# Order of the first stage: x in natural order and ahead of the own tile's weights, with early half products

### Which function is being tuned?

```python
def hybrid_mixer(h, w_in, gdn_conv_w, ...):
    (gq, gk, gv, gz, ga, gb, nq, nkv, ngate, sq, sk, sv, merge_logits) = split(h @ w_in)
    y_a = gated_deltanet(gq, gk, gv, gz, ga, gb, ...)   # silu(causal_depthwise_conv(q, k, v)) first
    y_b = native_sparse_attention(nq, nkv, ngate, ...)
    y_c = stick_breaking_attention(sq, sk, sv)
    merged = sum(sigmoid(merge_logits)[b] * (y[b] @ w_br[b]) for b in range(3))
    return merged @ w_out

for l in range(DEPTH):                                  # DEPTH is 1, x is 1 x 1024 x 1024 float32
    x = x + rms_norm(hybrid_mixer(rms_norm(x, g_mix_pre), ...), g_mix_post)
    x = x + rms_norm(squared_relu_mlp(rms_norm(x, g_ff_pre), w_ff1, w_ff2), g_ff_post)
```

### What does the change do?

All eight tiles of x are loaded in their order, through four buffers instead of two, with the first two pieces of the context weights between them; the own tile's weights come behind, through two buffers instead of three. Jobs 0 and 1 are computed in halves of 512 tokens, the first of them between the turns of tiles 4 to 7. The own tile's products follow jobs 3, 4, 5 and 6. GpSimd splits the weights of jobs 0 and 1; those of jobs 2 to 8 are split by ScalarE (high part) and VectorE (low part). Some semaphores are merged, and a few PSUM and SBUF places move.

```diff
+        EARLY_SPLITS = 2
+
+        def act_split(act, p):
+            act.wait_ge(w_loaded[p % 2], 16 * (p // 2 + 1))
+            nc.scalar.activation(w_hi[p % 2][:], w_raw[p % 2][:], ACT.Copy).then_inc(w_high, 1)
+
+        def dve_split(dve, p):
+            dve.wait_ge(w_high, p + 1)
+            nc.vector.tensor_tensor(w_lo[p % 2][:], w_raw[p % 2][:], w_hi[p % 2][:].bitcast(F32),
+                                    ALU.subtract).then_inc(w_split, 1)
+
         def run_job(pe, p):
 
             b = p % 2
             pe.wait_ge(w_split, p + 1)
-            if p >= 2:
-                pe.wait_ge(tile_evac[b], p // 2)
+            pe.wait_ge(tile_evac[b], p // 2)
             for k in range(KT):
...
+        def tokens_ready(pe, h):
+            pe.wait_ge(x_lo, TB // 2 * (h + 1))
+
+        def first_half(pe, p, h, lo, hi):
+
+            pe.wait_ge(w_split, p + 1)
+            tokens_ready(pe, h)
+            pe.wait_ge(cw_ok, 1)
+            for n in range(lo, hi):
+                k, part = divmod(n, 3)
+                w, r = ((w_hi, hT_hi), (w_hi, hT_lo), (w_lo, hT_hi))[part]
+                last = nc.tensor.matmul(PS[:, 2 * p + h, :], w[p][:, k, :], r[:, k, h * 512:(h + 1) * 512],
+                                        start=(n == 0), stop=(n == 3 * KT - 1))
+            return last
+
+
...
+        XB = 4
+        xin = [at(f"xin{i}", 92.25 + 4 * i, [D]) for i in range(XB)]
...
+        x_in = [sem(f"x_in{i}") for i in range(XB)]
...
         def load_x(sp, i):
-            if i >= 2:
-                sp.wait_ge(x_norm, i - 1)
-            sp.dma_start(xin[i % 2][:], x_v[ORDER[i]]).then_inc(x_in[i % 2], 16)
+            if i >= XB:
+                sp.wait_ge(x_norm, i - XB + 1)
+            sp.dma_start(xin[i % XB][:], x_v[i]).then_inc(x_in[i % XB], 16)
 
...
         def act_split_x(act, i):
             act.wait_ge(x_tr, i + 1)
-            t = ORDER[i]
-            src = pair(i % 2).rearrange("p (k n) -> p k n", n=P)
-            if t == OWN - 1:
-                nc.scalar.activation(h_own[:, :, 0:4], src[:, :, P - 4:P], ACT.Copy)
-            if t == OWN:
-                nc.scalar.activation(h_own[:, :, 4:OWNH], src, ACT.Copy)
-            nc.scalar.activation(hT_hi[:, :, t * P:(t + 1) * P], src, ACT.Copy).then_inc(x_hi, 1)
+            src = pair(2 + i % 2).rearrange("p (k n) -> p k n", n=P)
+            nc.scalar.activation(hT_hi[:, :, i * P:(i + 1) * P], src, ACT.Copy).then_inc(x_hi, 1)
+
+        def act_own_h(act):
+
+            act.wait_ge(x_lo, TB)
+            before, own = (pair(2 + i % 2).rearrange("p (k n) -> p k n", n=P) for i in (OWN - 1, OWN))
+            nc.scalar.activation(h_own[:, :, 0:4], before[:, :, P - 4:P], ACT.Copy)
+            nc.scalar.activation(h_own[:, :, 4:OWNH], own, ACT.Copy).then_inc(own_h, 1)
 
...
-                    nc.vector.tensor_tensor(hT_lo[:, :, s], pair(u % 2).rearrange("p (k n) -> p k n", n=P),
+                    s = slice(u * P, (u + 1) * P)
+                    nc.vector.tensor_tensor(hT_lo[:, :, s], pair(2 + u % 2).rearrange("p (k n) -> p k n", n=P),
                                             hT_hi[:, :, s].bitcast(F32), ALU.subtract).then_inc(x_lo, 1)
+                if i == 2:
+                    dve.wait_ge(cw_tr, 1)
+                    nc.vector.tensor_copy(cw, PS[:, 3, 0:NCW]).then_inc(cw_ok, 1)
 
...
@@ -343,96 +373,102 @@
             def load_own(u):
                 sp.dma_start(own_raw[OWN_BUF[u]][:], own_w(u)).then_inc(own_in[u], 16)
             load_x(sp, 0)
+            sp.dma_start(ident[:], A["c_ident"]).then_inc(consts_in, 16)
             sp.dma_start(g_pre[:], bc(A["g_mix_pre"], D)).then_inc(consts_in, 16)
-            sp.dma_start(ident[:], A["c_ident"]).then_inc(consts_in, 16)
             load_x(sp, 1)
+            load_pieces(sp, 0, 1)
+            load_x(sp, 2)
             sp.dma_start(cw_in[0:NCW, :], A["gdn_conv_w"].rearrange("i (c p) -> (i c) p", p=P)).then_inc(cw_loaded, 16)
-            load_own(U_GQ)
-            load_x(sp, 2)
-            load_x(sp, 3)
-            load_own(U_GZ)
-            load_x(sp, 4)
-            load_x(sp, 5)
-            load_x(sp, 6)
-            load_x(sp, 7)
-            load_own(U_NQ)
-            load_pieces(sp, 0, 1)
-
-            sp.wait_ge(own_done, 1)
-            load_own(U_SQ)
             load_pieces(sp, 1, 2)
+            for i in range(3, TB):
+                load_x(sp, i)
+            load_pieces(sp, 2, 4)
             sp.dma_start(consts[:, 0:g_end], A["c_gdn"]).then_inc(g_small_in, 16)
             sp.dma_start(alog, bc(A["gdn_a_log"], GH)).then_inc(g_small_in, 16)
             sp.dma_start(dtb, bc(A["gdn_dt_bias"], GH)).then_inc(g_small_in, 16)
             sp.dma_start(normg[:], bc(A["gdn_norm_g"], GD)).then_inc(g_small_in, 16)
-            load_pieces(sp, 2, P_STAGED)
+            load_own(U_GQ)
+            load_own(U_GZ)
+            load_pieces(sp, 4, 6)
+            sp.wait_ge(own_done, 1)
+            load_own(U_NQ)
+            load_pieces(sp, 6, 7)
+            sp.wait_ge(own_done, 2)
+            load_own(U_SQ)
+            load_pieces(sp, 7, P_STAGED)
 
         def pool_proj(pool):
-            split_pieces(pool, 0, P_STAGED)
+            split_pieces(pool, 0, EARLY_SPLITS)
...
         def pe_proj(pe):
             pe.wait_ge(consts_in, 32)
-            pe_turn_x(pe, 0)
-            pe_turn_x(pe, 1)
+            for i in range(3):
+                pe_turn_x(pe, i)
             pe.wait_ge(cw_loaded, 16)
-            nc.tensor.transpose(PS[:, 5, 448:448 + NCW], cw_in[0:NCW, :], ident[0:NCW, 0:NCW]).then_inc(cw_tr, 1)
-            pe_own_q(pe)
-            pe_turn_x(pe, 2)
+            nc.tensor.transpose(PS[:, 3, 0:NCW], cw_in[0:NCW, :], ident[0:NCW, 0:NCW]).then_inc(cw_tr, 1)
             pe_turn_x(pe, 3)
-            pe_own(pe, U_GZ, 6)
             pe_turn_x(pe, 4)
+            first_half(pe, 0, 0, 0, 8)
             pe_turn_x(pe, 5)
+            first_half(pe, 0, 0, 8, 16)
             pe_turn_x(pe, 6)
-            pe_own(pe, U_NQ, 7)
+            first_half(pe, 0, 0, 16, 24)
             pe_turn_x(pe, 7)
-            pe_own(pe, U_SQ, 4)
-            pe.wait_ge(x_lo, TB)
-            pe.wait_ge(g_small_in, 64)
-            for p in range(P_STAGED):
+            first_half(pe, 1, 0, 0, 24)
+            first_half(pe, 0, 1, 0, 24).then_inc(tile_done, 1)
+            first_half(pe, 1, 1, 0, 24).then_inc(tile_done, 1)
+            for p in range(2, P_STAGED):
                 run_job(pe, p)
-                if p == 0:
-                    pe.wait_ge(own_evac, 4)
-                    for src, bank in ((QT, 4), (sqT, 6)):
-                        for m in range(4):
-                            last = nc.tensor.transpose(bank4(bank)[:, m], src[:, m], ident[:])
-                        last.then_inc(q_turned, 1)
-                if p == 1:
...
+                if p == 2:
...
+                if p == 3:
+                    pe_own_q(pe)
+                if p == 4:
+                    pe_own(pe, U_GZ, 4, 1)
+                if p == 5:
+                    pe_own(pe, U_NQ, 6, 1)
...
+                if p == 6:
+                    pe.wait_ge(own_evac, 3)
+                    pe_turn_q(pe, QT, 4)
...
+                    pe_own(pe, U_SQ, 6, 3)
+                if p == 7:
+                    pe.wait_ge(own_evac, 4)
+                    pe_turn_q(pe, sqT, 6)
...
         def act_proj(act):
...
+            act_own_h(act)
             act.wait_ge(tile_done, 1)
             evac_done(nc.scalar.activation(abT[0:32, :], pair(0)[0:32, :], ACT.Copy), 0)
-            for i, (dst, bank) in enumerate(((QT, 4), (sqT, 6))):
-                act.wait_ge(q_turned, i + 1)
-                nc.scalar.activation(dst[:], bank4(bank), ACT.Copy).then_inc(q_copied, 1)
+            act_split(act, 2)
...
                     if c >= 2:
                         act.wait_ge(conv_sum, c - 1)
                     evac_done(nc.scalar.activation(xpad[c % 2][:, CONV - 1:], pair(p % 2), ACT.Copy), p)
+                    if p + 2 < P_STAGED:
+                        act_split(act, p + 2)
...
                 if c == 2:
+                    act_own_q(act)
                     act_softplus(act)
+                if c == 3:
+                    act.wait_ge(own_done, 2)
+                    nc.scalar.activation(z_tok[:], bank4(4), ACT.Silu).then_inc(own_evac, 1)
+                if c == 4:
+                    act.wait_ge(own_done, 3)
+                    nc.scalar.activation(QT[:], bank4(6), ACT.Copy, scale=float(ND) ** -0.5).then_inc(own_evac, 1)
+                    act.wait_ge(q_conv, 1)
+                    nc.scalar.activation(cq[:], cq[:], ACT.Silu).then_inc(q_act, 1)
+                    act.wait_ge(q_act, 1)
+                    nc.scalar.activation(sqq[:], cq[:], ACT.Square).then_inc(q_sq, 1)
+                if c == GH + 1:
+                    act.wait_ge(q_turned, 1)
+                    nc.scalar.activation(QT[:], bank4(4), ACT.Copy).then_inc(q_copied, 1)
```

(164 more changed lines are left out.)

### What does the profiler show before the change?

One profiled execution on the slowest core, in us unless ns is written; L12 is line 12 of the kernel. 1 busy time (PEld: TensorE's weight loads), 2 busy tenths in 40 slices (PEclk: granted clock), 3 DMA queues, 4 the chain that ended last, 5 costly groups with the idle time before them and its releaser, 6 DMA issues.

```text
span 751.0 us, 9204 instructions; the slowest of 8 cores (739.6 to 751.0 us)
## 1 busy us (share of the span) xinstructions
PE 669.4 (89%) x3783; PEld 512.7 (68%) x3783; DVE 429.6 (57%) x571; ACT 289.8 (39%) x361; POOL 93.8 (12%) x56
## 2 busy tenths in 40 slices
PE   2959999999898989999999799799799897699995
PEld 1736888887776877868778355466567765488874
DVE  2433164547786952433353637967654198699884
ACT  3432116125110102121121535577334574587672
POOL 0011323232111331102020000103000000000000
PEclk9979999999999999999999799799899998799999
DMA  8593010101123333111330984322050298699990
GB/s 275 174 284 103 28 57 29 60 28 57 63 71 92 113 100 97 57 30 68 104 140 24 278 278 144 119 75 84 29 194 31 112 313 295 206 301 350 329 333 29
DMA packets 30873, 104.25 MB, mean 139 GB/s; under 512 B 11328, under 2 KB 12784, under 8 KB 24688
## 3 DMA queue, kind: packets, MB, share of 16 engines
q1 hardware_dynamic: 24784, 102.03, 41.1%
q10 hardware_dynamic: 6048, 1.64, 0.9%
HBM read 95.14 MB, written 8.52 MB: 138 GB/s over the span
## 4 chain that ended last, share of the span: by engine, by line
PE 66%; DVE 15%; DMA 11%; ACT 3%; issue 2%; ACTq 1%; SPq 0%; PEldq 0%; DVEq 0%; PEld 0%
PE PS L244 13%; PE PS L684 11%; PE PS L1754 9%; PE PS L1181 6%; PE PS L772 5%; DMA ring<-in_w_own 4%; PE PS L1486 3%; PE PS L1460 3%; DVE R L993 2%; PE PS L452 2%; PE PS L1532 2%; DVE late_lo L1740 2%; DMA gate_raw<-in_w_own 2%; DVE outer L991 2%; DMA own_raw<-in_w_own 2%
## 5 line engine op out<-in xcount | busy, mean ns | idle before, releaser
L1740 DVE TENSOR_TENSOR late_lo<-ring,late_hi 128x2048 fp32r<-128x2048 f32 x41 | 93.5, 2289 | 13.5 <-ACT late_hi L1736 13.2
L684 PE MATMUL PS<-hT_hi,w_hi 128*128 128x512 f32 (+1 forms) x224 | 88.1, 394 | 2.0 <-ACT staging L697 2.0
L684 PE MATMUL PS<-hT_lo,w_hi 128*128 128x512 f32 (+1 forms) x224 | 88.3, 394 | 0.0
L684 PE MATMUL PS<-hT_hi,w_lo 128*128 128x512 f32 (+1 forms) x224 | 88.3, 394 | 0.0
L1736 ACT ACTIVATE late_hi<-ring 128x2048 fp32r<-128x2048 f32 x41 | 78.3, 1915 | 21.1 <-PE PS L1754 10.6
L229 POOL CAST w_hi<-w_raw 128x1024 fp32r<-128x1024 f32 x23 | 24.3, 1056 | 295.1 <-PE PS L684 156.9
L231 POOL TENSOR_TENSOR w_lo<-w_raw,w_hi 128x1024 fp32r<-128x1024 f32 x23 | 59.0, 2563 | 1.8
L1181 PE MATMUL PS<-gate_raw,h_own 128*128 128x512 f32 x96 | 52.1, 676 | 3.6 <-DMA gate_raw<-in_w_own 3.6
L684 PEld LDWEIGHTS PS<-hT_hi,w_hi 128*128 128x128 f32 x224 | 42.5, 190 | 10.2 <-issue 2.4
L697 ACT ACTIVATE staging<-PS 128x512 f32<-128x512 f32 (+1 forms) x28 | 15.9, 573 | 85.0 <-PE PS L684 60.4
L684 PEld LDWEIGHTS PS<-hT_hi,w_lo 128*128 128x128 f32 x224 | 42.5, 190 | 7.7
(11 more groups left out here) (312 smaller groups left out, 1298.2 us busy)
## 6 DMA issues: line engine op xcount, KB each, us to landing
ring<-in_w_own SPq DMA_DIRECT2D x42, 1024.0 KB, 11.4
gate_raw<-in_w_own SPq DMA_DIRECT2D x24, 512.0 KB, 7.7
w_raw<-in_w_ctx SPq DMA_DIRECT2D x23, 512.0 KB, 4.0
own_raw<-in_w_own SPq DMA_DIRECT2D x4, 2048.0 KB, 12.9
staged<-staging SPq DMA_DIRECT2D x12, 512.0 KB, 2.7
xin<-in_x SPq DMA_DIRECT2D x8, 512.0 KB, 6.1
skT<-staged SPq DMA_DIRECT2D x1, 2048.0 KB, 10.4
svraw<-staged SPq DMA_DIRECT2D x2, 1024.0 KB, 8.8
```

Source lines behind the costliest of these rows:

```text
L684: last = nc.tensor.matmul(PS[:, 6 + half, s.start - 512 * half:512], w[b][:, k, :], r[:, k, s], start=(n == 0), stop=(n == PER_JOB - 1))
L1740: nc.vector.tensor_tensor(late_lo[i % NSPLIT][:], ring[i % NRAW][:], late_hi[i % NSPLIT][:].bitcast(F32), ALU.subtract).then_inc(late_low, 1)
```

### How fast was the old version?

| | us |
|---|---|
| time, median of 3 | 750.33 (749.36 to 826.02) |
| profiled execution, time | 752.81 |
| profiled execution, span of its slowest core (core 4) | 751.0 |
| spans of the cores | 739.6 to 751.0 |
| busy: TensorE, VectorE, ScalarE, GpSimd | 669.4, 429.6, 289.8, 93.8 |
| granted TensorE clock of the cores, mean | 0.958 to 0.965 |

### Did it help?

Slower: a run takes 1.5% more time than it did.

In the first comparison the changed kernel took 760.57 us (758.4 to 834.1 us, 4 executions) against 749.85 us before: a ratio of 1.0146, 95% interval 1.0117 to 1.0176. Executions slowed by the clock of a die (here 826.0 us of the kernel before, 758.4 and 834.1 us of the changed one) are left out of the ratios. The profiled execution took 760.57 us, the span of its slowest core (core 2) is 758.7 us.

The account below looks back on a forecast made before the run. VectorE was taken to bound the start, TensorE the projections' end: 149 us of work and 19 us idle end the stage near 168 us, about 8.5 us less; with the rest unchanged, 741.5 us, range 735 to 748 us.

Parts of the forecast that it names:

- the sparse turns: First stage, turns of x tiles with little TensorE work between: a clock falling there would take back 2 to 4 us.
- the rest that moves along unchanged: Everything after the projections, behind a barrier: expected to shift earlier with the first stage, with no change of its own.
- The start: First stage through the projections: VectorE bounds its start, the last turn ends near 32 us, the stage near 168 us.
- its two terms, idle time and work: First stage, TensorE up to the last projection: 19 us idle and an estimated 149 us of work, ending near 168 us.
- That estimate: TensorE's work through the projections: 176.4 us less 24.1 us idle and 3.2 us of slow clock, 149 us.
- No wait for the later splits: Later weight splits, about 1.0 us on ScalarE and 1.2 us on VectorE, fit in an 11 us job without waits.
- The rival: Projection jobs: ScalarE's queue reaches splits late, TensorE waits 2 to 3 us at seven jobs, near 760 us; no separate chance.
- That each microsecond of this stage reaches the end: First stage to kernel end: its gain of about 8.5 us carries through, as the rest moves along unchanged.

### Why was the prediction wrong?

**The measured outcome: the clock of two cores.** Forecast were 741.5 us, 8.8 us less; the first comparison measured 760.57 us against 749.85 us. Its main cause is a granted clock of 0.81 that two neighbouring cores got from 602 us to the end, in the late products: they took 757.5 and 758.7 us, the other six 736.7 to 747.4 us, and between 650 and 700 us, busy throughout, one of the two did 200 matmuls where a core at 1.00 did 232. The metric is the slowest core's. The forecast allowed for a lower clock only during the sparse turns, at 2 to 4 us; for the late products it put the term at nothing, as part of the rest that moves along unchanged. That the work of the change needs these microseconds is ruled out: the same program in two further comparisons, on two different chips, took 750.03 us against 752.49 us and 749.19 us against 752.32 us, with no core below a mean clock of 0.954 in 20 executions. What stays open is what set it off. In the first comparison all four executions of the changed kernel had cores at a mean clock of 0.936 or less. The kernel before had none in its profiled execution (0.958 to 0.965), and three more, at 749.15 to 750.33 us, were shorter than that one; so there the change may have helped it along, and in the two later comparisons it did not. The chip of the first is not recorded. Holding TensorE for 10.0 us in the first stage was meant to show whether the lower clock hangs on a dense first stage, and leaves that open, as no run beside it had such a pair.

The Trainium skill ("TensorE: Matmul & The Clock Gate", section "Seeing it yourself") tells of a peak-current limiter that takes a whole die to 13/16 of the clock once three of its cores run dense matmuls. The level agrees with the 0.81 of this trace. That it takes the whole die does not; by that, cores 0 and 1 would have ended near 757 us too, but they ran at 1.00 between 650 and 700 us and ended at 737.9 and 743.5 us. And in the profiled executions of the changed kernel in the second and third comparison all eight cores ran these products together at 0.99 to 1.00 (650 to 700 us).

**The start: right in its end, in part by luck.** That the first stage would end near 168 us, 8.5 us earlier, held: the last projection ended at 167.2 us on the mean of the cores, 8.4 us earlier. But its two terms, idle time and work, were off against each other. The first turn began at 9.5 us on core 2, as forecast, but the tiles came every 3.5 us instead of 2.7 us: beside GpSimd's two splits three norms took 1.7 to 2.1 us instead of 1.29 us, VectorE stood 1.2 us for the turned convolution weights, whose copy follows the third norm in its queue, and the first five turns took 1.94 to 1.97 us, later ones 0.87 us (the granted clock reads 1.00 for all of them). The last turn ended near 34.8 us instead of 32 us, but by then TensorE had worked 19.0 us instead of 13 us, slow turns included. So it idled 15.8 us, not 19 us, and its work up to the last projection was 151.4 us, where 149 us were estimated. That estimate took off 24.1 us of idle time, which are two stretches alone, where the kernel before idled 24.8 us up to 176.35 us; and it had neither the slow turns nor a job that took 12.7 us on core 2, where the granted clock fell to 0.78 (120 to 125 us).

**"The rest of the program follows a barrier and should move along unchanged": the step that failed in the sum.** A new wait sits right at that border. The next stage's first job may write its PSUM bank only after ScalarE has copied the turned `sqT` out of it, and this copy stood behind an evacuation, a table load and a SiLU. TensorE stopped 4.0 us and then ran at half clock until 177.3 us, where 14 matmuls took 6.1 us instead of 3.2 us. Of these 6.9 us in all, 1.2 us are made up by a wait for the convolution that it has ahead of the next stage's first turn when there is no such stop: from the last projection to that turn went 14.8 us instead of 9.3 us. With that one copy moved ahead of the gates in ScalarE's queue, all else as changed, the kernel took 744.45 us beside 750.03 us with the change as it is and 752.49 us before. So the wait cost 5.6 us (in the profiled executions the first turn comes 4.0 us earlier without it; where the rest lies is not shown), and without it the gain is 8.0 us, the 8.5 us that the start was worth but for half a microsecond. It is why the change gained only 2.5 and 3.1 us even where no pair of cores was slow.

**No wait for the later splits: right in this profile.** They took 1.05 us on ScalarE and 1.22 us on VectorE, and the job's matmuls follow each other without idle time ahead of them. The rival, seven waits of 2 to 3 us for ScalarE's in-order queue, did not come about; but that queue did reach something late, the `sqT` copy, once.

**That each microsecond of this stage reaches the end: right but for a small part.** Holding TensorE for 10.0 us near 51 us, with a stretch at half clock behind it, ended the last projection 12.0 us later and made the kernel 11.0 us longer than the change alone.

### What carries over to other kernels?

When work is moved to a later place in a stage, follow its last consumer: the PSUM bank that it holds, and the place of the copy that frees it in an in-order queue. A stage that ends 8.4 us earlier gives only 2.9 us to the next one if a 0.6 us copy is queued behind the last product. On eight cores the slowest decides, so look at the clock of every core before a difference is put down to the program, and measure again, on another chip if there is one, when two of them differ from the rest.

### What did the hardware show beside that?

- Two neighbouring cores can run at a granted clock of 0.81 while the other two of their die run at 1.00, and it was another pair in another execution. The dips to 0.50 come on these cores as on the others (from 640 to 642 us on cores 0 and 2 alike).
- A stop of 4.0 us was followed by 6.1 us at a clock of 0.50, with TensorE busy throughout: 14 matmuls, most of them at 0.63 us instead of 0.39 us.
- VectorE's convolutions became faster with GpSimd idle beside them: in the first 170 us a multiply-add over 1024 columns took 1.55 us on the mean of 15 in the changed kernel, where it took 2.22 us on the mean of 13 before. The chain of the run with the copy moved shows both cases within one convolution, core 5; GpSimd works on a split of weights from 169.25 to 172.11 us, beside the first:

```profile
169.88 3.32 DVE acc L582
...
173.22 1.30 DVE acc L582
```

The Trainium skill ("SBUF — State Buffer", section "SBUF: two separate sides") says that VectorE, in an operation with two inputs in SBUF, and GpSimd lock one pair of ports for a whole instruction and the loser stands; the 2.0 us that the first multiply-add takes longer agree with a wait of that kind.
